# Splitting weights six pieces ahead instead of four, and storing a drained block two pieces after its drain

### What is the reference?

```python
def reference(x, ...):
    x = first_block(x, ...)      # hybrid mixer (SSD scan, gated linear attention), MLP, two layer norms
    return second_block(x, ...)  # two attention layers: grouped, latent and neighbourhood heads

def hybrid_mixer(h, w_in, ...):
    proj = h @ w_in                                   # 2048 wide in, many columns out
    ...                                               # conv, SSD per group, GLA per head
    branch_ssd = y @ w_ssd_branch
    branch_gla = o @ w_gla_branch
    merged = (jax.nn.sigmoid(gate_ssd + gate_bias[0]) * branch_ssd
              + jax.nn.sigmoid(gate_gla + gate_bias[1]) * branch_gla)
    return merged @ w_out

def squared_relu_mlp(h, w_up, w_down):
    return jnp.square(jax.nn.relu(h @ w_up)) @ w_down
```

### Which lines change?

The distance of the conversions becomes 6 pieces; the rings keep their sizes (4 raw, 8 split). The drain stays at position 3 of the next block, and the store moves to position 5, in a function of its own. Side chains keep their old lead (LEAD = 4), except that of the latents, which begins two positions later, since it loads what the stores wrote.

```diff
 RAW_RING = 4
 SPLIT_RING = 8
-AHEAD = 4
+AHEAD = 6
+DRAIN, STORE = 3, 5
+LEAD = 4
...
         def latents(l):
-            for _ in range(AHEAD):
+            for _ in range(STORE + 1):
                 yield
...
-            for _ in range(2 * AHEAD):
+            for _ in range(2 * LEAD):
                 yield
...
                 A(drained[:, b.half, 0, 0:b.n], bank[2 * b.half][:, 0:b.n], ACT.Copy).then_inc(*drain_act(b.number))
-                act.wait_ge(*drain_dve[b.number])
-                to = rows(dram[b.info[0]])[:, :, b.info[1]:b.info[1] + b.n]
-                act.dma_start(to, drained[:, b.half, :, 0:b.n]).then_inc(*stored[b.half](b.number))
             if b.kind == "ssd_branch":
                 h = b.info[0]
                 sigmoid(s_gate, 0, h)
-                act.wait_ge(*drain_dve[b.number])
-                act.dma_start(gated[:, :, h * BLK:(h + 1) * BLK], drained[:, b.half, :, :]).then_inc(
-                    *stored[b.half](b.number))
-                if h + 1 < NB:
-                    gate_of(s_gate, s_grow, h + 1, 0)
...
+        def store(b):
+
+            if b.kind == "dram":
+                act.wait_ge(*drain_act[b.number])
+                act.wait_ge(*drain_dve[b.number])
+                to = rows(dram[b.info[0]])[:, :, b.info[1]:b.info[1] + b.n]
+                act.dma_start(to, drained[:, b.half, :, 0:b.n]).then_inc(*stored[b.half](b.number))
+            if b.kind == "ssd_branch":
+                h = b.info[0]
+                act.wait_ge(*drain_dve[b.number])
+                act.dma_start(gated[:, :, h * BLK:(h + 1) * BLK], drained[:, b.half, :, :]).then_inc(
+                    *stored[b.half](b.number))
+                if h + 1 < NB:
+                    gate_of(s_gate, s_grow, h + 1, 0)
...
                     if p + AHEAD < len(places):
                         convert(p + AHEAD)
-                    if b.number and q == min(AHEAD, b.pieces) - 1 and not blocks[b.number - 1].flush:
+                    if b.number and q == min(DRAIN, b.pieces - 1) and not blocks[b.number - 1].flush:
                         result(blocks[b.number - 1])
+                    if b.number and q == min(STORE, b.pieces - 1) and not blocks[b.number - 1].flush:
+                        store(blocks[b.number - 1])
```

More of the change, by code:

```diff
@@ L493, in ssd_shared @@
         def ssd_shared():
-            for _ in range(AHEAD):
+            for _ in range(LEAD):
                 yield
@@ L1463, in stream @@
                     result(b)
+                    store(b)
                 for s in b.after:
```

### What did one profiled run look like?

One profiled execution on the slowest core, in us unless ns is written; L12 is line 12 of the kernel. 1 busy time (PEld: TensorE's weight loads), 2 busy tenths in 40 slices (PEclk: granted clock), 3 DMA queues, 4 the chain that ended last, 5 costly groups with the idle time before them and its releaser, 6 DMA issues.

```text
span 3321.2 us, 35212 instructions
## 1 busy us (share of the span) xinstructions
PE 3054.7 (92%) x13922; PEld 2496.4 (75%) x13922; DVE 1859.4 (56%) x2379; ACT 1442.5 (43%) x1865; POOL 57.8 (2%) x37
## 2 busy tenths in 40 slices
PE   9999999899889999799899999999788898888898
PEld 7888887777768666578688888887677677777676
DVE  4444446777675555555555645555545646545645
ACT  4444445444544444444443434434434445434444
POOL 0000000100110000000000000000000000000000
PEclk8999999999999999899999999999899999899899
DMA  6777775555557455476466565655566566666564
GB/s 213 218 220 218 217 227 170 165 184 188 173 168 262 139 184 166 149 265 213 159 194 178 199 190 180 204 174 178 181 191 194 173 201 195 196 198 191 177 188 159
DMA packets 348474, 634.25 MB, mean 191 GB/s; under 512 B 37328, under 2 KB 60180, under 8 KB 345236
## 3 DMA queue, kind: packets, MB, share of 16 engines
q1 hardware_dynamic: 268736, 506.13, 49.6%
q10 hardware_dynamic: 79572, 125.85, 11.2%
HBM read 578.47 MB, written 53.43 MB: 190 GB/s over the span
## 4 chain that ended last, share of the span: by engine, by line
PE 73%; DVE 12%; DMA 6%; ACT 5%; ACTq 2%; issue 2%; DVEq 0%
PE bank L873 21%; PE bank L875 21%; PE bank L874 21%; DVE w_lo L1482 4%; DVE arena L1569 2%; ACT w_hi L903 2%; PE bank L479 2%; DMA arena<-in_sin 1%; PE bank L726 1%; PE bank L745 1%; PE bank L547 1%; ACTq L1346 1%; PE bank L638 1%; PE bank L645 1%; ACT arena L982 1%
## 5 line engine op out<-in xcount | busy, mean ns | idle before, releaser
L1482 DVE TENSOR_TENSOR w_lo<-raw,w_hi 128x1024 fp32r<-128x1024 f32 (+2 forms) x980 | 1174.5, 1217 | 1051.9 <-ACT w_hi L903 1044.0
L873 PE MATMUL bank<-w_lo,x_hi 128*128 128x512 f32 (+1 forms) x3920 | 1555.6, 397 | 28.3 <-DVE stage L1987 19.1
L874 PE MATMUL bank<-w_hi,x_hi 128*128 128x512 f32 (+1 forms) x3920 | 1533.3, 391 | 0.0
L875 PE MATMUL bank<-w_hi,x_lo 128*128 128x512 f32 (+1 forms) x3920 | 1533.2, 391 | 0.0
L903 ACT ACTIVATE w_hi<-raw 128x1024 fp32r<-128x1024 f32 (+2 forms) x980 | 999.0, 1044 | 1097.0 <-PE bank L875 582.5
L873 PEld LDWEIGHTS bank<-w_lo,x_hi 128*128 128x128 f32 x3920 | 750.4, 191 | 194.1 <-DVE stage L1987 20.3
L875 PEld LDWEIGHTS bank<-w_hi,x_lo 128*128 128x128 f32 x3920 | 748.5, 191 | 154.6
L874 PEld LDWEIGHTS bank<-w_hi,x_hi 128*128 128x128 f32 x3920 | 750.3, 191 | 148.7 <-issue 1.9
L908 ACT ACTIVATE x_hi<-bank 128x512 fp32r<-128x512 f32 (+1 forms) x120 | 66.9, 589 | 258.6 <-PE bank L479 253.1
L479 PE MATMUL bank<-ident,arena 128*128 128x128 f32 x472 | 80.7, 330 | 105.9 <-DVE arena L1782 48.2
L1487 DVE TENSOR_TENSOR x_lo<-bank,x_hi 128x512 fp32r<-128x512 f32 (+1 forms) x120 | 78.2, 679 | 164.5 <-ACT x_hi L908 163.9
(11 more groups left out here) (180 smaller groups left out, 1270.8 us busy)
## 6 DMA issues: line engine op xcount, KB each, us to landing
raw<-in_w_in SPq DMA_DIRECT2D x496, 512.0 KB, 4.5
raw<-in_w_up SPq DMA_DIRECT2D x128, 512.0 KB, 3.9
raw<-in_w_down SPq DMA_DIRECT2D x128, 512.0 KB, 4.7
raw<-in_w_out SPq DMA_DIRECT2D x96, 512.0 KB, 4.4
raw<-in_w_ssd_branch SPq DMA_DIRECT2D x64, 512.0 KB, 5.5
proj<-stage ACTq DMA_DIRECT2D x62, 512.0 KB, 6.3
arena<-proj ACTq DMA_DIRECT2D x52, 512.0 KB, 5.3
raw<-in_w_gla_branch SPq DMA_DIRECT2D x32, 512.0 KB, 5.7
```

The costliest lines, as they stand in the source:

```text
L873: pe.matmul(o, x_hi[:, xk, tokens(t)], w_lo[:, r, k, 0:b.n], start=a, stop=False)
L874: pe.matmul(o, x_hi[:, xk, tokens(t)], w_hi[:, r, k, 0:b.n], start=False, stop=False)
L875: op = pe.matmul(o, x_lo[:, xk, tokens(t)], w_hi[:, r, k, 0:b.n], start=False, stop=z_)
L1482: TT(w_lo[:, p % SPLIT_RING, 0:b.per, 0:b.n], raw[:, p % RAW_RING, 0:b.per, 0:b.n], w_hi[:, p % SPLIT_RING, 0:b.per, 0:b.n].bitcast(F32), ...
```

### How fast was the old version?

| | before |
|---|---|
| median of 3 runs | 3322.92 us (3320.24 to 3323.34) |
| profiled execution, its own time | 3322.72 us |
| its span | 3321.2 us |
| TensorE busy | 3054.7 us, 92% |
| VectorE busy | 1859.4 us, 56% |
| ScalarE busy | 1442.5 us, 43% |
| mean granted TensorE clock | 0.957 |
| one `w_hi` (L903), one `w_lo` (L1482) | 1044 ns, 1217 ns |
| one of the four drain operations of an MLP block (L2021, L2023) | 0.69 us |

### Did it help?

Run time went up by 1.7%.

The kernel became slower: 3379.25 us median (3373.08 to 3382.97) against 3323.13 us for the kernel before in the same series, a ratio of 1.0167 with a 95% interval from 1.0147 to 1.0186. The forecast was 3340 us, at most 3362 us.

A forecast was written before the change was run, and what follows sets the result against it. The prediction took TensorE, busy 92% of the span, to bound the kernel. Its terms, -4 - 2 + 8 + 11 + 8 = +21 us, less some unseen slack, gave 3340 us, range 3318 to 3362.

The forecast's parts named there:

- weights in hand: Whole run: TensorE waits 2.0 us for a `w_lo` piece, so two more pieces can save no more than that.
- the gate as a cost: Split ring of 8 slots: ScalarE and VectorE run one piece before TensorE, not three; early work starts up to 5.4 us later.
- the MLP blocks: MLP blocks: 5.4 us are left for one `w_hi`, one `w_lo` and four drain operations, about 5.1 us; nearly no cost.
- +8 for the grouped units: Before the first grouped unit's loads, where ScalarE already met the gate: 4 us lost in each of two layers, 8 us.
- +11 for the latents: Latents chain two positions later: TensorE's wait before the latent unit's transposes grows by 5.4 us in two layers, 11 us.
- +8 for the branch blocks: Drains of four branch blocks: 5.4 us left for about 7 us of work, some 2 us each, 8 us.
- -2 and -4 for savings: Saved: at most 2.0 us of `w_lo` waits, and 4 us from ScalarE's stop for the drain and the store's issue.
- The store, sized at -4 us: Before the GLA chain: ScalarE's stop for VectorE's half of the drain and the store's issue, a saving of 4 us.
- The forecast's way to the other side: Chains start from TensorE's results, not the ring; ScalarE's freedom shortens GLA and attention chains by 12 us: 3311 us.
- slack: Whole run: an unseen allowance, given no size of its own, taken off the +21 us to reach 3340 us.

### Why was the prediction right about the direction and wrong about the size?

**The main cause.** The weights come in pieces, which ScalarE and VectorE split into `w_hi` and `w_lo`, and the change is slower because the ring that holds the split pieces still has 8 slots. Converting piece p + 6 in position p needs the slot of piece p - 2, where p + 4 needed that of p - 4, so ScalarE and VectorE lost two of the pieces by which their side work could run before TensorE. Shortening the ring from 8 to 6 in the old kernel, with conversions still four ahead, leaves the same two pieces of lead and took 3401.27 us; six ahead with the store left at its drain took 3399.34 us; the old kernel took 3319.77 us beside them. This wait for the slot, the gate, therefore costs about 80 us. The later store, with the later start of the latents that it forces, gives back 20 to 24 us of that (3399.34 to 3379.25 us, from two series; 79.6 and 56.1 us above the old kernel of each). With conversions four ahead the two together gain 5.3 us (3314.43 us): the later latents alone cost 14.1 us (3333.84 us), and the later store takes 19.4 us off that.

**What the prediction had right.** It said that weights in hand can save no more than 2.0 us, since TensorE waited no longer than that for a `w_lo`, and the wait is 2.1 us after. It named the gate as a cost and the direction came out. It gave the MLP blocks next to nothing, because the work of a drain fits into two pieces (1.04 + 1.22 + 4 x 0.69, which is 5.0 and not 5.1 us, in 5.4), and the MLP took 677.7 against 677.6 us.

**The first step that failed: the SSD groups had no term in the sum.** The sum was +8 for the grouped units, +11 for the latents, +8 for the branch blocks, -2 and -4 for savings. The SSD groups, the second longest stage, stood at nothing, and no reason was given, though the forecast itself said that whatever ScalarE and VectorE prepare early starts up to 5.4 us later. At the end of a group VectorE had worked before TensorE's product and only waited for it; after the change its operations stood behind a conversion whose slot came free in the same microseconds, and it read the product 2.9 us after its end and not 0.1 us. The group looked at took 68.21 and not 64.56 us, the stage 25.6 us more: TensorE's idle time in it grew from 56.0 to 75.6 us, its busy time from 534.9 to 540.9 us. With the ring of 6 alone the stage took 26.4 us more, with conversions four ahead and the store moved 3.4 us less. The growth of the busy time is not safely the change's: with only the latents begun later, which leaves this stage as it was, TensorE was busy 538.6 us in it, and the stage took 590.0 us against 590.9.

**The second: the attention layers were mis-sized by half.** The terms for the grouped and the latent units came to 19 us; measured 18.5 + 18.7 = 37.2 us. It is the gate's term that was too small: 4 us a layer in the forecast, 20.9 and 20.4 us with the ring of 6 alone. The forecast let the gate delay one thing in a layer, the loads of the first grouped unit. With the ring of 6 alone TensorE's waits in layer 1 grew at four places: for the latents' norms from 9.5 to 13.7 us, for the drains of blocks from 10.1 to 11.6, before the latent unit's transposes from 5.1 to 6.3, and a new wait of 4.7 us for the neighbourhood's load of `proj`. The latents' term, 11 us for both layers, measured 14.1 us by itself, but the nearness is luck: the wait that was to grow by 5.4 us grew by 2.9, and what grew besides was the wait for a drain behind the norms of the first grouped unit, 6.7 to 10.8 us, since the grouped units follow the latents in one chain and moved with them. After the whole change TensorE stood 14.4 us at that drain and 8.7 us, not 10.5, before the latent unit's transposes. The two causes do not add in full: the layers lose 37.2 us with both (and the store moved), 41.3 with the gate alone and 16.4 with the later latents alone.

**The third: branch blocks and the start.** The four branch blocks were to cost 8 us; the merge stage lost 4.3 us, 3.2 of it waits of TensorE for their results (3.0 to 6.2 us). The first projections lost 4.5 us that the sum did not have, 2.6 of it one new wait of TensorE at their start.

**The store, sized at -4 us, gave more.** The GLA heads took 11.2 us less with the change and 7.9 us less with the store moved and conversions four ahead. Before, ScalarE waited for VectorE's half of the drain and issued the store and two loads of gates between its sigmoid and its next `w_hi`, 3.34 us in all; after, that `w_hi` followed the sigmoid at once, and VectorE's log chain began 6.3 us after TensorE's product began (1206.12 - 1199.85) and not 8.9 us (1178.74 - 1169.84). TensorE's wait for the chain fell from 22.7 to 13.7 us in three heads. The gate does not slow this stage (313.5 us with the ring of 6, 314.8 us before), which fits a chain that starts from TensorE's own product.

In sum: -11.2 for the GLA heads, +25.6, +37.2, +4.3 and +4.5 make +60.4 us, and the span grew by 60.3 us; the forecast had +21, cut to +17 for slack. The forecast's way to the other side was that the chains start from TensorE's own results and that ScalarE's freedom shortens the GLA and attention chains by 12 us; that holds for the GLA heads only.

The Trainium skill, "Trainium Architecture — The Big Picture", section "Inside one NeuronCore", says that each engine has its own instruction stream and that the engines are tied together only by semaphores. The traces agree: VectorE's two side operations, which do not need TensorE's last product, began only after the `w_lo` in front of them, 2.5 us after TensorE's product had begun (627.38 - 624.89), where they had begun 2.3 us before it (615.99 - 613.67). The Trainium skill, "Perfetto Trace Analysis", section "Optimization Strategy", says that a gap which comes back on the engine that should be full can mean that there are too few buffers for the next tile. Here it does: TensorE's wait of 1.1 us before a group's first step comes back in seven groups when two slots of the ring are taken away, and the old kernel has none of them.

### What carries over to other kernels?

When one in-order engine does both a prefetch and other work, the distance of the prefetch and the size of its ring are one choice: the ring size less the distance is how far the other work may run before the consumer. Before a longer distance, read how long the consumer waits for the prefetched data (2.0 us here) and which side chains use the lead; if the first is small, the slots are worth more as lead. Take the issue of a store out of the way of the next piece of work only where it stands on a chain that the busiest engine waits for, and look for what must then start later.

### What was not expected?

- Not all of the longer time is waiting. TensorE was busy 15.1 us longer for the same 13922 matmuls, 23.4 us longer with the ring of 6 (3078.1 us busy). From 2560 to 2567 us, which holds the end of the 14.43 us wait and what follows, the granted clock was 0.71 on average, so part of it ran at the lower level of 1.2 GHz; in plain blocks it was 1.00, 2.4 GHz. How much of the 15.1 us is the change's is open, since the busy time of the SSD groups alone lay between 531.0 and 538.6 us in the three kernels with four ahead and a ring of 8, whose stage took 587.5 to 590.9 us.
- The engine that was given more distance waited more: ScalarE's `w_hi` stood 1072.7 us for TensorE and not 582.5 us, at an unchanged 1044 ns each.
- Starting one chain two positions later cost 14.1 us, and hardly where it was expected: the wait for a drain behind another unit's norms grew more than the chain's own.
- Moving only the store, with the latents where they were, was not run. That it gains 19.4 us is measured between two kernels whose latents begin late.
